# Suffix sums of the decays from fp32r parts in one PSUM bank, and the squares of the GLA heads at their copy

### What is the reference?

```python
log_a = log_sigmoid(glr @ w_gla_a + b_gla_a) / GLA_TAU      # decay of the GLA keys, 4 heads x 64
log_f = log_sigmoid(mf + b_m_f)                             # forget gate of the mLSTM, 4 heads
# GLA state over a block:    S = exp(b_last) * S + sum_s (k_s * exp(b_last - b_s))^T v_s,  b = cumsum(log_a)
# mLSTM memory over a block: ws = exp(F_last - F_s + i_s - m),  C = decay * C + sum_s ws_s k_s^T v_s, F = cumsum(log_f)
o_g = o_g * rsqrt(mean(o_g * o_g) + eps) * gla_norm * silu(gr)   # norm of each GLA head
```

### Which lines change?

- The logs are split into two fp32r parts each: ScalarE copies them (`la_hi`), VectorE subtracts (`la_lo`), in two pieces, tiles 4 to 6 and tiles 0 to 3. The seven `later` sums on VectorE go; the mLSTM total is a reduction.
- `suffix(i)` is no longer tri x tile + ones x later. PSUM keeps the running sum in one bank: `later_out` (ones minus tri) times the parts of tile i+1 is added to what the bank holds, which makes it the sum of all later tiles, and then `later_in` (tri) times the parts of tile i. All suffix sums are in bank 6; `total` and `largest` are in bank 7.
- In the list, the suffix sums stand between halves of the projections mk0 to mk2, whose evacuations move behind the last projection. The multiplication of the keys of tile 0 moves behind the largest exponent on VectorE, and the gate additions into `log_parts`.
- For the GLA heads, ScalarE squares each pair of heads behind its own copy (`square_g`), where both copies came first.

```diff
@@ -111,10 +111,11 @@
     o += [("decay_z", 0), ("decay_z", 1)] + half(1, 5) + [("decay_z", 2), ("decay_z", 3)] + half(1, 6) + [("decay_z", 4), ("decay_z", 5)]
-    o += half(1, 7) + [("decay_z", 6), ("decay_logs",)] + [x for n in range(8, 13) for x in half(1, n)] + [("suffix", 6), ("suffix", 5)]
-    o += half(1, 13) + [("suffix", 4)] + split("mk0") + [("suffix", 3)] + own("mk0") + split("mk1") + [("suffix", 2), ("suffix", 1)]
-    o += own("mk1") + split("mk2") + [("suffix", 0), ("total",)] + own("mk2") + [("largest",)] + split("mk3") + own("mk3")
-    o += [("largest_spread",)]
+    o += half(1, 7) + [("decay_z", 6), ("decay_logs",)] + half(1, 8) + half(1, 9) + [("log_parts",)]
+    o += half(1, 10) + half(1, 11) + half(1, 12) + [("suffix", 6)] + half(1, 13) + [("suffix", 5)] + split("mk0")
+    o += [("mm", "mk0", 0), ("suffix", 4), ("mm", "mk0", 1), ("suffix", 3)] + split("mk1") + [("mm", "mk1", 0), ("suffix", 2)] + split("mk2")
+    o += [("mm", "mk1", 1), ("suffix", 1), ("mm", "mk2", 0), ("suffix", 0), ("total",), ("mm", "mk2", 1), ("largest",)] + split("mk3")
+    o += [("mm", "mk3", 0), ("largest_spread",), ("mm", "mk3", 1)] + [("evac", f"mk{n}") for n in range(4)]
 
...
@@ -141,7 +142,7 @@
     o += [("head_root", "m", 0), ("head_root", "m", 1), ("prefix_s", 0), ("turn", "gv"), ("turn_late", "gv"), ("prefix_s", 1)]
-    o += [("head_scale", "m", 0), ("head_scale", "m", 1), ("state_m", 0), ("m_out", 0), ("mixed_g", 0), ("mixed_g", 1)]
+    o += [("head_scale", "m", 0), ("head_scale", "m", 1), ("state_m", 0), ("m_out", 0), ("mixed_g", 0), ("square_g", 0), ("mixed_g", 1), ("square_g", 1)]
     o += [("state_m", 1), ("m_out", 1), ("head_sum", "g", 0), ("state_m", 2), ("head_sum", "g", 1), ("head_root", "g", 0)]
...
@@ -237,7 +238,9 @@
     over = order.index(("prefix_end",))
-    misc = Ring([(x, MISC_OWNER[x[0]], MISC_BANKS + (PRE_BANKS if n > over else ())) for n, x in enumerate(order) if x[0] in MISC_OWNER])
+    own_bank = {"suffix": MISC_BANKS[0:1], "total": MISC_BANKS[1:2], "largest": MISC_BANKS[1:2]}
+    misc = Ring([(x, MISC_OWNER[x[0]], own_bank.get(x[0], MISC_BANKS + (PRE_BANKS if n > over else ())))
+                 for n, x in enumerate(order) if x[0] in MISC_OWNER])
     pres = [x[1:3] for x in order if x[0] == "pre" and x[3] == 1]
...
@@ -266,6 +269,7 @@
         std, late_keys = sb("std", [NP]), sb("late_keys", [2, P])
+        later_in, later_out = sb("later_in", [P], F32R), sb("later_out", [P], F32R)
 
...
@@ -280,7 +284,7 @@
                                       ("w_hi", [KD, WIDE], F32R), ("w_lo", [KD, WIDE], F32R), ("pad", [560], F32),
-                                      ("la", [NP, LA], F32), ("nz", [NP, GK], F32), ("gt", [NP, P], F32),
+                                      ("la", [NP, LA], F32), ("nz", [NP, LA], F32), ("gt", [NP, P], F32),
                                       ("gtT", [NP, P], F32)])
...
@@ -295,6 +299,10 @@
                                       ("sw1", [H, T], F32), ("sw2", [H, T2], F32), ("qs", [H, T], F32)])
+
+        la_hi = Memory(nc, "g", pf.start["nz"], [("hi", [NP, LA], F32R)])["hi"]
+        la_lo = Memory(nc, "n", pf.start["la"], [("lo", [NP, LA], F32R)])["lo"]
+        PARTS = (slice(4, NP), slice(0, 4))
 
...
@@ -477,11 +485,11 @@
 
-            def mm(x):
+            def mm(x, part=None):
 
                 j = JOB[x]
                 out = ps[:, OWN_BANKS[j % 4], 0:T]
-                if j >= 4:
+                if j >= 4 and part != 1:
                     pe.wait_ge(sem("own_taken"), j - 3)
...
@@ -505,7 +513,8 @@
 
-                for n in range(H if x in FIRST_OUT else 0, KD):
+                tiles = range(H if x in FIRST_OUT else 0, KD) if part is None else range(part * HALF, (part + 1) * HALF)
+                for n in tiles:
                     k = (n + H) % KD if x.startswith("out") else n
...
@@ -514,7 +523,8 @@
                     u = pe.matmul(out, ring[:, slot_of(("w", j)), k * P:(k + 1) * P], mov[:, k, :], start=n == 0, stop=n == KD - 1)
-                u.then_inc(sem("own_done"), 1)
+                if part != 0:
+                    u.then_inc(sem("own_done"), 1)
 
...
@@ -576,12 +586,12 @@
                 b = begin(("suffix", i))
-                pe.wait_ge(sem("later_sums"), NP - 1)
-                mm = pe.matmul(b[:, 0:LA], tri[:, :], pf["la"][:, i, :], start=True, stop=i == NP - 1)
+                pe.wait_ge(sem("la_lo"), 1 if i >= PARTS[0].start else 2)
                 if i < NP - 1:
-                    later = pf["nz"].rearrange("p a b -> p (a b)")[:, i * LA:(i + 1) * LA]
-                    mm = pe.matmul(b[:, 0:LA], ones[:, :], later, start=False, stop=True)
-                end(mm)
+                    for la in (la_hi, la_lo):
+                        pe.matmul(b[:, 0:LA], later_out[:, :], la[:, i + 1, :], start=False, stop=False, skip_group_check=True)
+                pe.matmul(b[:, 0:LA], later_in[:, :], la_hi[:, i, :], start=i == NP - 1, stop=False, skip_group_check=True)
+                end(pe.matmul(b[:, 0:LA], later_in[:, :], la_lo[:, i, :], start=False, stop=True, skip_group_check=True))
 
...
@@ -873,11 +883,15 @@
                 act.wait_ge(sem("z_taken"), 2 * NP)
-                S(act.activation(pf["nz"][:, :, :], pf["nz"][:, :, :], ACT.Exp))
+                S(act.activation(pf["nz"][:, :, 0:GK], pf["nz"][:, :, 0:GK], ACT.Exp))
                 act.wait_ge(sem("forget_ready"), 1)
                 S(act.activation(dif[:, :, :], dif[:, :, :], ACT.Exp))
-                S(act.activation(pf["nz"][:, :, :], pf["nz"][:, :, :], ACT.Ln, bias=ones[:, 0:1]))
+                S(act.activation(pf["nz"][:, :, 0:GK], pf["nz"][:, :, 0:GK], ACT.Ln, bias=ones[:, 0:1]))
                 S(act.activation(dif[:, :, :], dif[:, :, :], ACT.Ln, bias=ones[:, 0:1]), "logs_ready")
+            def log_parts():
+                act.wait_ge(sem("la_ready"), 1)
+                for i in PARTS:
+                    S(act.activation(la_hi[:, i, :], pf["la"][:, i, :], ACT.Copy), "la_hi")
 
...
@@ -885,7 +899,7 @@
                     act.wait_ge(sem("kg_decayed"), n - 1)
-                S(act.activation(dif[:, i, :], bank(x)[:, GK:LA], ACT.Copy))
+                S(act.activation(dif[:, i, :], bank(x)[:, GK:LA], ACT.Copy), "later_read")
                 S(act.activation(decayed(n), bank(x)[:, 0:GK], ACT.Exp, scale=1.0 / TAU), "misc_taken_act")
...
@@ -1005,13 +1019,13 @@
             def head_sum(kind, p):
-                src = ho["hm" if kind == "m" else "og"][:, 2 * p:2 * p + 2, :]
                 if kind == "m":
                     act.wait_ge(sem("hm_ready"), 2 * p + 2)
-                else:
-
-                    act.wait_ge(sem("misc_filled"), misc.filled(("head_sum", "m", p)))
-                S(act.activation(ho["sq"][:, 2 * p:2 * p + 2, :], src, ACT.Square), "heads_squared")
+                    S(act.activation(ho["sq"][:, 2 * p:2 * p + 2, :], ho["hm"][:, 2 * p:2 * p + 2, :], ACT.Square), "heads_squared")
+
+            def square_g(p):
+                act.wait_ge(sem("misc_filled"), misc.filled(("head_sum", "m", p)))
+                S(act.activation(ho["sq"][:, 2 * p:2 * p + 2, :], ho["og"][:, 2 * p:2 * p + 2, :], ACT.Square), "heads_squared")
 
...
@@ -1148,34 +1162,40 @@
                 V(dve.tensor_scalar(pf["la"][:, i, 0:GK], z, 0.0, None, ALU.min), "z_taken")
-                V(dve.scalar_tensor_tensor(out=pf["nz"][:, i, :], in0=pf["la"][:, i, 0:GK], scalar=2.0, in1=z, op0=ALU.mult,
+                V(dve.scalar_tensor_tensor(out=pf["nz"][:, i, 0:GK], in0=pf["la"][:, i, 0:GK], scalar=2.0, in1=z, op0=ALU.mult,
                                            op1=ALU.subtract), "z_taken")
                 V.tick("misc_taken_dve")
 
             def decay_logs():
                 dve.wait_ge(sem("logs_ready"), 1)
                 la = pf["la"]
-                V(dve.tensor_tensor(la[:, :, 0:GK], la[:, :, 0:GK], pf["nz"][:, :, :], ALU.subtract))
+                V(dve.tensor_tensor(la[:, :, 0:GK], la[:, :, 0:GK], pf["nz"][:, :, 0:GK], ALU.subtract))
                 V(dve.tensor_tensor(wsr[:, :, :], wsr[:, :, :], dif[:, :, :], ALU.subtract))
-                V(dve.tensor_tensor(la[:, :, GK:LA], wsr[:, :, :], valid_p[:, 0, :].unsqueeze(2).to_broadcast([P, NP, H]), ALU.mult))
-
-                later = pf["nz"].rearrange("p a b -> p (a b)")[:, 0:(NP - 1) * LA].rearrange("p (a b) -> p a b", b=LA)
-                V(dve.tensor_copy(later[:, NP - 2, :], la[:, NP - 1, :]), "later_sums")
-                for i in reversed(range(NP - 2)):
-                    V(dve.tensor_tensor(later[:, i, :], later[:, i + 1, :], la[:, i + 1, :], ALU.add), "later_sums")
-                V(dve.tensor_tensor(small[:, 0:H], later[:, 0, GK:LA], la[:, 0, GK:LA], ALU.add), "total_ready")
-
-            def suffix(i):
+                V(dve.tensor_tensor(la[:, :, GK:LA], wsr[:, :, :], valid_p[:, 0, :].unsqueeze(2).to_broadcast([P, NP, H]), ALU.mult), "la_ready")
+
+                V(dve.tensor_copy(later_in[:, :], tri[:, :]), "later_in")
```

(27 more changed lines are left out.)

### What did one profiled run look like?

One profiled execution on the slowest core, in us unless ns is written; L12 is line 12 of the kernel. 1 busy time (PEld: TensorE's weight loads), 2 busy tenths in 40 slices (PEclk: granted clock), 3 DMA queues, 4 the chain that ended last, 5 costly groups with the idle time before them and its releaser, 6 DMA issues.

```text
span 397.8 us, 7017 instructions; the slowest of 8 cores (394.6 to 397.8 us)
## 1 busy us (share of the span) xinstructions
PE 380.3 (96%) x2724; PEld 359.6 (90%) x2724; DVE 202.6 (51%) x464; ACT 124.9 (31%) x240; POOL 45.0 (11%) x54
## 2 busy tenths in 40 slices
PE   2899999999999999999999999999999999999993
PEld 2799988888988889999899989999999999999992
DVE  2598423433815707986679578555454545500002
ACT  2354671175515295375110431120000000211111
POOL 1002300000020008654000000500000000000000
PEclk9999999999999999999999999999999999999998
DMA  7996579000420006633445132999977888846921
GB/s 191 341 300 198 146 248 312 5 2 0 124 89 1 2 1 152 229 108 130 147 149 166 47 117 109 302 273 295 322 258 270 265 259 264 264 162 236 319 82 60
DMA packets 20206, 69.05 MB, mean 174 GB/s; under 512 B 2825, under 2 KB 3373, under 8 KB 20173
## 3 DMA queue, kind: packets, MB, share of 16 engines
q1 hardware_dynamic: 19197, 67.14, 52.7%
q0 software_dynamic: 688, 1.22, 1.4%
q10 hardware_dynamic: 288, 0.24, 0.2%
HBM read 67.16 MB, written 1.43 MB: 172 GB/s over the span
## 4 chain that ended last, share of the span: by engine, by line
PE 90%; DVE 4%; DMA 3%; issue 1%; SPq 0%; ACT 0%; DVEq 0%; ACTq 0%
PE banks L516 37%; PE banks L501 11%; PE banks L543 8%; PE banks L545 8%; PE banks L544 8%; DMA ring<-in_xp 3%; PE banks L621 2%; PE banks L622 2%; PE banks L623 2%; PE banks L608 2%; PE banks L527 1%; PE banks L635 1%; PE banks L580 1%; PE banks L574 1%; PE banks L682 1%
## 5 line engine op out<-in xcount | busy, mean ns | idle before, releaser
L516 PE MATMUL banks<-hw,ring 128*128 128x146 f32 x1168 | 152.5, 291 | 8.6 <-DMA ring<-in_w 8.3
L516 PEld LDWEIGHTS banks<-hw,ring 128*128 128x128 f32 x1168 | 150.0, 193 | 9.4 <-DMA ring<-in_w 8.5
L543 PE MATMUL banks<-p_w_hi,p_hT_hi 128*128 128x512 f32 (+1 forms) x168 | 61.9, 368 | 0.9 <-DVE p_w_lo L1086 0.9
L545 PE MATMUL banks<-p_w_hi,p_hT_lo 128*128 128x512 f32 (+1 forms) x168 | 60.3, 359 | 0.0
L544 PE MATMUL banks<-p_w_lo,p_hT_hi 128*128 128x512 f32 (+1 forms) x168 | 60.1, 358 | 0.0
L501 PE MATMUL banks<-f_hid,ring 128*128 128x146 f32 x352 | 44.2, 287 | 0.0
L501 PEld LDWEIGHTS banks<-f_hid,ring 128*128 128x128 f32 x352 | 44.0, 189 | 0.0
L543 PEld LDWEIGHTS banks<-p_w_hi,p_hT_hi 128*128 128x128 f32 x168 | 31.7, 189 | 5.4 <-DVE p_w_lo L1086 1.2
L545 PEld LDWEIGHTS banks<-p_w_hi,p_hT_lo 128*128 128x128 f32 x168 | 31.7, 189 | 4.6
L544 PEld LDWEIGHTS banks<-p_w_lo,p_hT_hi 128*128 128x128 f32 x168 | 31.7, 189 | 4.3
L1052 ACT ACTIVATE f_ge<-f_c 128x146 f32<-128x146 f32 x22 | 7.2, 325 | 71.8 <-DVE f_c L1481 71.8
(11 more groups left out here) (338 smaller groups left out, 468.2 us busy)
## 6 DMA issues: line engine op xcount, KB each, us to landing
ring<-in_w SPq DMA_DIRECT2D x103, 512.0 KB, 5.2
ring<-in_xn SPq DMA_DIRECT2D x14, 512.0 KB, 4.6
ring<-in_xp SPq DMA_DIRECT2D x7, 512.0 KB, 11.5
m_masks<-in_masks SPq DMA_DIRECT2D x1, 657.0 KB
xw<-in_xw SPq DMA_DIRECT2D x2, 292.0 KB, 4.3
out_y<-f_y SPq DMA_DIRECT2D x1, 292.0 KB, 2.4
m_C_s<-in_sc SPq DMA_DIRECT2D x1, 258.0 KB
out_C_po<-s_C_po POOLq DMA_DIRECT2D x1, 258.0 KB, 9.7
```

The lines of the kernel that those rows point to most:

```text
L516: u = pe.matmul(out, ring[:, slot_of(("w", j)), k * P:(k + 1) * P], mov[:, k, :], start=n == 0, stop=n == KD - 1)
L543: pe.matmul(out, x_hi, w_hi, start=k == 0, stop=False)
L545: u = pe.matmul(out, x_lo, w_hi, start=False, stop=k == KD - 1)
```

### How fast was the old version?

| | before |
|---|---|
| time, median of 3 runs | 398.99 us |
| time of the profiled execution | 399.64 us |
| span of its slowest core (core 6) | 397.8 us |
| spans of the 8 cores | 394.6 to 397.8 us |
| granted TensorE clock, mean of each core | 0.994 to 0.998 |
| TensorE busy | 380.3 us (96%) |
| VectorE busy | 202.6 us (51%) |
| ScalarE busy | 124.9 us (31%) |
| TensorE's share of the chain that ended last | 90% |

### What happened to the run time?

Run time went down by 0.64%.

The changed kernel takes 396.46 us (median of 4 runs, 395.94 to 397.19), against 399.13 us for the kernel before beside it: 2.67 us less. The ratio on record is 0.9936, with a 95% interval of 0.9924 to 0.9947 (the two medians alone give 0.9933). The profiled execution has spans of 392.8 to 394.6 us on the eight cores (394.6 to 397.8 before), at granted clocks of 0.993 to 0.997.

What follows compares the result with a forecast made beforehand. The prediction took TensorE to set the end from 92.80 to 110.33 us. From 399.0 us it took 2.3 us for the suffix sums and 0.5 us for the GLA squares, giving 396.2 us, range 395.2 to 397.6.

Steps and rivals of the forecast that it cites:

- The squares: GLA heads: a square made after its own copy is ready 1 us earlier; TensorE gains 0.4 to 0.5 us.
- The price of the products: TensorE, suffix sums: thirteen fp32 matmuls at 0.44 us out, 26 fp32r at 0.125 us in; about 2.5 us saved.
- The logs' parts are ready in time: Ahead of the suffix sums: first pair of parts done near 91.3 us, before TensorE's first sum at 92.80 us.
- The waits on the single bank: Suffix sums: TensorE waits for ScalarE to take the last sum, one or two waits of 0.2 us, about 0.3 us.
- The rival by which the changed kernel would have been slower: Suffix sums: six waits of about 0.7 us for ScalarE, 4.2 us in all, ending near 400.2 us; chance 0.03.
- The largest exponent and the order: Behind the suffix sums: largest exponent and last split end close to when TensorE comes to half 2,0; no gain counted.
- Nothing is given back: Behind the suffix sums: all follows TensorE, so the net gain of 2.3 us should reach the end.
- The terms of the prediction for the suffix sums: TensorE, suffix sums: 2.5 us saved by cheaper products, about 0.3 us of waits; net gain put at 2.3 us.

### Why was the prediction right, and which of its terms was off?

**Main cause.** The kernel is faster because TensorE, which sets the end, has less to do for the suffix sums: 26 products of 260 columns in fp32r, with the logs split into two parts, at 0.12 us each take the place of 13 fp32 ones at 0.44 us. With the products alone put back to fp32, the stretch of the sums grew from 15.65 to 17.30 us and the time from 396.46 to 398.05 us, so they bring 1.65 us of the 2.57 us gained by the stretches. The squares of the GLA heads, each made right behind its own copy, bring 0.62 us: with them alone moved the kernel took 398.19 us against 399.08 us.

**The price of the products.** The prediction took 0.44 us for an fp32 product and, from fp32r products of 256 columns elsewhere in the kernel, about 0.125 us for a new one, 2.5 us saved. Right: they measure 0.12 us, and 13 x 0.44 - 26 x 0.12 = 2.6 us. The Trainium skill, "FP8 and Floating Point Precision", section "TensorE Precision Notes", has true fp32 go through the array in 4 passes; the ratio in the trace, 0.44 to 0.12 us, is 3.7, near it.

**The logs' parts are ready in time.** The prediction had the first parts ready ahead of the first sum. Right: VectorE was done with them at 90.05 us, and TensorE went from the prefix products into the sums at 91.45 us without a gap.

**The waits on the single bank.** This is the term that was mis-sized. All sums go through one PSUM bank, so that each has to wait until ScalarE has read the one before. The prediction put the waits at one or two of 0.2 us, 0.3 us in all. There were four, of 0.15 to 0.25 us, 0.88 us together: sums 4, 3, 1 and 0, counted down from 6, each waited for ScalarE to leave the bank. The period on TensorE is 1.0 us for half a projection and 0.48 us for a sum. A sum's reading takes ScalarE 0.6 us, and where a weight copy of 1.06 us precedes it, 1.7 us, more than the 1.48 us of the period; so it was ahead of sums 3, 1 and 0. At sum 4 the evacuation of a prefix group (0.60 us) and the reading of sum 5 stood in the way. With those weight copies cut to an eighth the three waits went, and the stretch fell by 0.80 us; that of sum 4 stayed. So more than a third of what the cheaper products save, 0.95 us of 2.6 us (2.6 - 1.65), does not arrive. The rival by which the changed kernel would have been slower, six waits of 0.7 us, was this same mechanism at five times its size.

**The largest exponent and the order.** The prediction gave them no gain. With the products back in fp32 the stretch was still 0.30 us shorter than before (17.30 against 17.60 us). The chains point to where. From the start of `total`, the product that follows the last suffix sum, to the second product of the next prefix half they read 5.50 us before (105.26 to 110.76), with two projections of 2.0 us in it, and 4.26 us after (103.17 to 107.43), with one and a half: 1.50 and 1.26 us for all but the projections. With the products in fp32 it is 4.17 us (105.99 to 110.16), or 1.17 us. The difference lies at `largest` and the projection behind it. Before, TensorE was idle for 0.06 us ahead of it, and VectorE had reduced its input only 0.15 us earlier (kernel before, core 6: the row of VectorE's timeline, then rows of the chain):

```profile
107.29 0.20 DVE L1180 TENSOR_REDUCE small<-dif 128x4 f32<-128x28 f32 x1
...
107.58 0.06 issue
107.64 0.27 PE banks L594
107.91 2.12 PE banks L516 x16
```

That is 0.45 us above the 2.00 us of a projection. After, the same product takes 0.15 us and the half projection behind it 1.06 us, 0.21 us above its 1.00 us, and no idle time stands ahead. So about 0.24 us went there in the changed kernel. That VectorE's input is now ready in better time is the likely cause; it was not tested by itself.

**The squares.** Forecast at 0.4 to 0.5 us, measured at 0.62 us. The mechanism is as forecast, the 0.39 us of idle time ahead of the first head sum is gone; the rest is the head sum's own row, which fell from 0.73 to 0.49 us, as part of the same wait. The square comes 1.6 us earlier behind its copy, not 1 us (before, the copy starts at 235.03 us and its square at 237.08 us, after at 231.74 and 232.18 us); this changes nothing, as TensorE has other products to do until then.

**Nothing is given back.** The 126.1 us between the two places are the same before and after, so that what TensorE gains at the sums reaches the heads in full. Behind the heads the cores spread by 1 us or more in either kernel; that the gain reaches the end is shown by the time, 2.67 us less, against 2.57 us by the stretches.

**The sum, and luck.** The terms of the prediction for the suffix sums, 2.5 us less 0.3 us of waits, make 2.2 us; it went on with 2.3 us. Measured were 1.95 us there, and 0.62 us where 0.5 us were forecast for the squares. The waits were underrated by 0.6 us, and this was nearly made up by what was left out or put too low: 0.24 us at the largest exponent, 0.1 us each at the products and at the squares. That the forecast total of 2.8 us lies so near the 2.67 us measured is in part luck.

### What carries over to other kernels?

Where TensorE sets the end, price each product by a row of the same type and a like width in the same trace. Here 2.6 us of saving priced in this way came to 1.65 us on TensorE, as the shorter products laid waits bare. If sums share one bank, write down the reading engine's whole list between two of them, copies for other stages included, and compare its length with TensorE's period: here a copy that stood between product and read became a wait, as the period (1.48 us) was shorter than copy and read together (1.7 us). A wait of this kind can hide as a longer row in the chain, so compare the rows of one line with one another.

### What did the runs show of the hardware that was not expected?

A wait can show in the profile as a longer operation: the first head sum had a row of 0.73 us in the chain behind its wait and 0.49 us without one, and two fp32r products had 0.24 us unheld and 0.48 us behind a wait for ScalarE. The idle time booked for the line of the sums (0.6 us for three sums) was thus less than what those sums lost (their rows in the chain fell by 0.73 us with the copies cut short).
